# A hybrid trunk layer on four cores: the early loads on one queue, and two wide chunks moved ahead of the first tall chunk

**Trace summary.** How to read it: one execution, slowest core, us unless ns; L and a number is a source line. 1 busy time by engine, 2 the same in 40 slices (tenths; PEclk the granted TensorE clock), 3 DMA queues, 4 the chain that set the end, 5 groups by cost and what they waited for, 6 DMA issues and landing times.

```text
span 969.6 us, 10850 instructions; the slowest of 8 cores (6.7 to 969.6 us)
## 1 busy us (share of the span) xinstructions
PE 863.8 (89%) x4546; PEld 458.7 (47%) x4546; DVE 328.5 (34%) x525; ACT 239.4 (25%) x343; POOL 68.2 (7%) x138
## 2 busy tenths in 40 slices
PE   6899989999999999997999988889777877787776
PEld 4656656666666666655666633323222222332222
DVE  3667338367463573552755521010000000000001
ACT  4534225345253454341433210011000000000000
POOL 1000000100000000000000000000000000000000
PEclk9999999999999999999999999989999999999999
DMA  8989988888988899989688789999999999999995
GB/s 343 422 348 371 332 318 332 345 317 320 348 342 321 308 339 347 337 311 349 234 326 332 270 356 424 427 428 399 428 429 429 425 431 427 425 431 427 428 429 212
DMA packets 37439, 353.08 MB, mean 364 GB/s; under 512 B 4168, under 2 KB 4168, under 8 KB 5648
## 3 DMA queue, kind: packets, MB, share of 16 engines
q1 hardware_dynamic: 19728, 180.64, 46.1%
q0 software_dynamic: 17648, 171.71, 45.0%
q10 hardware_dynamic: 16, 0.05, 0.0%
HBM read 351.86 MB, written 0.52 MB: 363 GB/s over the span
## 4 chain that ended last, share of the span: by engine, by line
PE 59%; DMA 38%; DVE 1%; issue 1%; SPq 1%; ACT 1%; DVEq 0%; ACTq 0%
DMA ring_sb<-weights 38%; PE wide_ps L614 28%; PE tall_ps L654 16%; PE tall_ps L656 8%; PE tall_ps L674 2%; PE turn_ps L573 1%; PE turn_ps L727 1%; DVE w_lo_sb L1084 1%; ACT w_hi_sb L826 0%; PE y_ps L753 0%; PE turn_ps L805 0%; PE turn_ps L785 0%; PE turn_ps L734 0%; PE turn_ps L771 0%; PE tall_ps L699 0%
## 5 line engine op out<-in xcount | busy, mean ns | idle before, releaser
L654 PE MATMUL tall_ps<-x_hl_sb,w_hi_sb 128*128 128x512 f32 x640 | 235.1, 409 | 9.8 <-DVE w_lo_sb L1084 9.8
L614 PE MATMUL wide_ps<-ring_sb,x_t_sb 128*64 128x512 f32 (+1 forms) x768 | 161.6, 567 | 39.7 <-DMA ring_sb<-weights 38.3
L656 PE MATMUL tall_ps<-x_hl_sb,w_lo_sb 128*128 128x256 f32 x640 | 181.3, 283 | 0.0
L1084 DVE TENSOR_TENSOR w_lo_sb<-ring_sb,w_hi_sb 128x1024 fp32r<-128x1024 f32 (+1 forms) x98 | 116.5, 1213 | 139.1 <-ACT w_hi_sb L826 138.4
L654 PEld LDWEIGHTS tall_ps<-x_hl_sb,w_hi_sb 128*128 128x128 f32 x640 | 122.1, 191 | 70.2 <-issue 40.2
L614 PE MATMUL wide_ps<-ring_sb,x_own_sb 128*64 128x512 f32 x640 | 144.9, 598 | 0.0
L495 POOL DMA_DIRECT2D ring_sb<-weights x123 | 65.2, 530 | 871.2 <-PE wide_ps L614 610.5
L656 PEld LDWEIGHTS tall_ps<-x_hl_sb,w_lo_sb 128*128 128x128 f32 x640 | 122.9, 192 | 0.0
L614 PEld LDWEIGHTS wide_ps<-ring_sb,x_t_sb 128*64 128x64 f32 x768 | 54.4, 138 | 144.4 <-issue 95.7
L826 ACT ACTIVATE w_hi_sb<-ring_sb 128x1024 fp32r<-128x1024 f32 (+1 forms) x98 | 99.6, 1044 | 75.3 <-DMA ring_sb<-weights 43.4
L614 PE MATMUL wide_ps<-ring_sb,hidden_t_sb 128*64 128x512 f32 (+2 forms) x368 | 80.2, 579 | 22.9 <-DMA ring_sb<-weights 22.9
(11 more groups left out here) (169 smaller groups left out, 579.4 us busy)
## 6 DMA issues: line engine op xcount, KB each, us to landing
ring_sb<-weights SPq DMA_DIRECT2D x86, 1024.0 KB, 10.2
ring_sb<-weights POOLq DMA_DIRECT2D x42, 2048.0 KB, 20.5
ring_sb<-weights SPq DMA_DIRECT2D x41, 2048.0 KB, 20.6
ring_sb<-weights POOLq DMA_DIRECT2D x79, 1024.0 KB, 9.8
x_raw_sb<-x_win SPq DMA_DIRECT2D x4, 512.0 KB, 5.8
ring_sb<-weights SPq DMA_DIRECT2D x1, 576.0 KB, 5.8
x_own_sb<-x_own SPq DMA_DIRECT2D x1, 536.0 KB, 21.7
ring_sb<-weights POOLq DMA_DIRECT2D x1, 512.0 KB, 17.2
```

Of the source, the lines that this page charges most:

```text
L614: mm = pe.matmul(wide(w)[OWN * j:OWN * j + OWN, first:first + n], stationary(w, PER * k + i), weights[:, at:at + n], start=k == 0 and i == ...
L654: pe.matmul(bank, hi[:, cols], x.rearrange("p o t -> p (o t)"), start=m == 0 and k == 0, stop=False, skip_group_check=True)
L656: mm = pe.matmul(bank[:, 0:SEQ], lo[:, cols], x[:, 0, :], start=False, stop=m == 1 and k == KT // 2 - 1, skip_group_check=True)
L1084: V.tensor_tensor(lo_of(chunk_of[chunk])[:, cols], weights[:, cols], high(index, m)[:, 0:cols.stop - cols.start].bitcast(F32), ALU.subtrac ...
```

**Timings so far.**

| what | value |
|---|---|
| time, three runs | 967.55, 969.39, 973.7 us, median 969.39 |
| profiled execution: its span (the slowest core, core 2) | 969.6 us |
| spans of the other working cores (0, 4, 6) | 958.1, 956.0, 956.8 us |
| dt: last product ends, first kv product starts | 21.8 us |
| last kv product ends | 47.4 us |
| first tall chunk on TensorE | 50.83 to 58.22 us |
| 48 to 58 us: granted TensorE clock | 0.83 |
| 22 to 48 us: DMA | 420 GB/s |
| 130 to 562 us: TensorE busy, DMA | 422.76 of 432 us, 319 GB/s |
| 562 to 969 us: TensorE busy, DMA | 324.19 of 407 us, 413 GB/s |

**Reference program.**

```python
def token_mixer(x, ...):
    proj = x @ w_in
    z, xbc, dt, q, k, v, ga, gb = jnp.split(proj, IN_SPLITS, axis=-1)
    xbc = jax.nn.silu(causal_depthwise_conv(xbc, conv_w, conv_b))
    xs, bm, cm = jnp.split(xbc, ...)
    dt = jax.nn.softplus(dt + dt_bias)
    y = ssd_chunked(xh, dt, -jnp.exp(a_log), bm, cm)    # 8 groups of heads
    ...                                                 # skip, silu(z), group norm
    y_att = sliding_window_sink_attention(q, k, v, sinks)
    merged = jax.nn.sigmoid(ga) * (y_ssd @ w_pa) + jax.nn.sigmoid(gb) * (y_att @ w_pb)
    return merged @ w_o

h = token_mixer(x, ...)
x = layer_norm(alpha * x + h)
x = layer_norm(alpha * x + (silu(gate) * up) @ w_down)  # SwiGLU, 5632 hidden
```

**Change tried.** GpSimd's share of the loads begins at load 11 in place of 7 (load 0 is dt, 1 to 8 are kv). Two wide chunks are done right after the turn of the keys, ahead of the first tall chunk, and the first group has 14 wide chunks between its tall ones in place of 16: after its tall chunks 2, 2, 3, 2, 2, 3 in place of 2, 3, 3, 2, 3, 3. The order of the loads follows: load 9 was the first tall chunk, and is the first wide one; loads 9 and 10 are now the two wide chunks and load 11 the tall one.

```diff
-ALONE = 6
+ALONE = 10
...
-LIGHTS = [16, 14, 14, 14, 14, 14, 13, 13]
+EARLY = 2
+LIGHTS = [14, 14, 14, 14, 14, 14, 13, 13]
...
     add("k_turn", turns=1)
+    lights(EARLY)
```

**Estimate beforehand.** Tail bound by DMA from 562 us, the mixer before it by TensorE, so early idle time counts: -4 - 3 + 1.7 = -5.3, perhaps 2 more, -7. Predicted 962 us, range 954 to 971.

**Outcome.** The edit saved 0.73% of the run time.

The changed kernel takes 961.64 us (median of 20 runs) against 968.38 us before (20 runs): ratio 0.9927, 95% interval 0.9902 to 0.9952, so 0.7% faster, 5 to 10 thousandths.

What follows compares the result with a forecast made beforehand.

Steps and rivals of the forecast that it cites:

- a gain under 1%: Whole kernel's time: 962 us predicted, within 1% of before given 0.60, faster by over 1% 0.33, slower by over 1% 0.07.
- the queue part: First 71 us: early loads in order on one queue save 4 of TensorE's 6.4 us waits, perhaps 2 more in keys.
- The two wide chunks as cover: Between last key product and first tall chunk: cover the 2.1 us wait, up to 1.5 less clock loss; counted 3 us.
- TensorE's new wait ahead of the third tall chunk: First group: VectorE's step sizes end late, two wide chunks cover in place of three; 1.7 us of new idle time.
- What TensorE saves early moves the end one for one: Mixer to end: the mixer follows TensorE, the tail's bytes stay the same, so early savings shorten the whole time equally.
- The strongest way to the other side: Key stage: one queue carries only 273 GB/s, last key chunk lands near 49 us, time about 973 us; no own chance.

**Why the prediction was right in its time, and wrong in where the time came from.**

The predicted time, 962 us, was met (961.64), and so was the forecast of a gain under 1%. The sum behind it was not the one that the chip made. That the total came out is luck: one term was far too large, and a gain of the slowest core that the sum did not have stood in for it.

The main cause of the 6.7 us (968.38 to 961.64) is the two wide chunks moved ahead of the first tall chunk, not the later start of GpSimd's loads (the queue part, below). With the chunks moved and GpSimd's loads left as before the kernel took 0.9909 of the time before (0.9878 to 0.9939); with the queue part and no chunk moved 0.9989 (0.9957 to 1.0020).

- *The queue part, by which x and the key chunks come in the order of use on one queue, counted at 4 us and perhaps 2 more: this step failed.* The last piece of x did come 2.6 us sooner. But GpSimd's next loads, issued from 24 us on, took half the rate while the last key chunks were on their way, and these landed 5 us apart, the last at 40.1 us. The wait moved from dt, the first product, to the last keys. At the end of the key stage 0.7 to 2.5 us were left on the four cores, 1.5 in the mean, and with this part alone the time did not measurably move. Even where three more loads were taken from GpSimd, so that the last key product ended at 41.4 us in place of 45.6, the time stayed at 962.18: the DMA ran at 413 to 418 GB/s without a pause to 75 us, and TensorE waited 3.0 us for a later load instead.
- *The two wide chunks as cover while ScalarE and VectorE split the first tall chunk, counted at 3 us: right, a little small.* From the last key product to the end of the first tall chunk are 10.82 us before (47.40 to 58.22) and 10.74 after (45.60 to 56.34), with two wide chunks of 3.58 us done besides: 3.7 us.
- *TensorE's new wait ahead of the third tall chunk, with one wide chunk less to cover it, counted at 1.7 us: right.* It is 1.8 us on all four cores.
- *"What TensorE saves early moves the end one for one": this step failed for the core that sets the time, and holds for the other three only roughly.* The three terms as measured on core 2, -1.8 - 3.7 + 1.8, make -3.7 us. In the two profiled executions the mixer of the three other cores ends 3.8 us sooner, but over the runs their median span fell by 2 to 3 us (from 957.3 to 957.7 before, on three chips, to 954.5 and 955.0 in two sets of runs after). The time fell by 6.7. The rest is the slowest core: its lag, that is, its span less the median of the other three, fell from 9 to 10 us to 4 to 5 in both sets. The prediction held the mixer to follow TensorE; on the slowest core TensorE waits for late loads, 9.2 us between 75 and 560 us before and 5.0 after, where the other cores wait 0.3 us at most. When the third tall chunk's wait was taken away, the three others gained 1.3 us and the time did not fall (961.89 us).

Why the lag fell is open. Before, the DMA moved 323 GB/s from 46 to 62 us, as the ring of weight chunks was full; after, 419, and every kernel with the two chunks ahead had no such pause. But the pause does not decide it: with 14 wide chunks in the first group and none ahead of the first tall chunk, the slowest core had no pause (405 GB/s) and a lag of 15.8 us. (That kernel also did the turn of q later, which added a wait of 1.6 to 2.1 us.) With two ahead and 16 in the first group as before, two being taken from the sixth, the lag was 8.3 us and the slowest core's median span 962.0 us; the whole change on the same chip gave 4.4 and 959.6, the kernel before 9.4 and 966.5. So the two chunks ahead bring 4.5 of the slowest core's 6.9 us without the two fewer behind them, and whether those bring the rest is not shown: the two kernels' times, 963.67 and 962.07 us, are not told apart. Why one core of four gets its loads later than the rest is open as well: nothing here shows it.

The strongest way to the other side, that one queue would not carry the rate, did not come. It took SyncE's 4.1 of 6.2 MB from 5 to 20 us, 273 GB/s, for what one queue can carry, and that was its share beside GpSimd's queue: alone, from 8 to 24 us after the change, SyncE's queue moved 422 GB/s (core 2). Its 973 us also left out the third tall chunk's 1.7 us.

**What to carry to other kernels.**

Where several cores run one program, read the slowest core's trace beside an ordinary one: a sum made from waits that all cores share says roughly what the ordinary cores gain, and the slowest may give that back or gain more. Where the DMA is at its full rate, a better order of loads may only move the wait to the next load, as it did when three more loads were taken from GpSimd and the time stayed at 962.18 us. Filler work is worth most where TensorE would stand still, 3.7 us here for two chunks; that it also frees buffers while the queue would pause may help the slowest core, which is not shown. Before moving filler work away from a place, look whether it just covers another engine's chain there, here VectorE's, which cost 1.8 us.

**What the runs showed of the hardware.**

- Two queues with work got half the rate each: 1 MB chunks landed 5 us apart on SyncE's queue while GpSimd's was loading, 2.5 us apart when SyncE's was alone, at 421 to 424 GB/s in sum.
- Before the change one core of the four was the slowest in 49 of 54 runs, another one on each of three chips (0, 6 and 4), by a median of 9 to 10 us. It need not stay the same one: with the change, cores 2 and 4 of the third chip were the slowest in four runs of nine each.
- A wait of TensorE for a load can cost more than itself. The granted clock over the next 4 us was 0.50, the lower of its two levels (1.2 and 2.4 GHz), behind a wait of 5.35 us, 0.57 behind one of 2.82 us and 1.00 behind one of 3.54 us.
